# A decoder layer on eight cores: the order of the first loads, the warming matmuls, and the first and last slice in halves

### What is the reference?

```python
mod = (silu(c) @ ada_w + ada_b)[:, None, :]
sh1, sc1, gt1, sh2, sc2, gt2 = split(mod, 6)
h = rms_norm(x, norm1_g) * (1.0 + sc1) + sh1
proj = h @ w_in                       # feeds the three mixers and the gates
...
x = x + gt1 * (merged @ w_out)
h = rms_norm(x, norm2_g) * (1.0 + sc2) + sh2
x = x + gt2 * (conv_gated_mlp_up(h) @ w_down)
```

### What was edited?

The loads of cols and c move from SyncE's queue to ScalarE's, c first; SyncE issues all parts of x ahead of everything else. The load of w_lr and of the first weight tile (gv 0, `load(0)`) moves from in front of the last part of x to behind the first block of ada_w. The 20 matmuls on ones go away. For the first slice of h the modulation is made ahead of the multiplication by n_rstd, and the multiplication, h_hi and the first product of TensorE work in halves of 512 positions. In the last slice of the down projection TensorE finishes the left half of the columns before it begins the right one, and each half is copied when it is complete.

```diff
-WARM = 20
+OUT_PARTS = ((0, 4), (4, 8))
@@ SyncE
-        sp.dma_start(cols[:], a["cols"]).then_inc(s("cols_in"), 16)
-        sp.dma_start(c_row[:], a["c"]).then_inc(s("c_in"), 16)
         for n, (k0, k1) in enumerate(X_PARTS):
-            if n == len(X_PARTS) - 1:
-                sp.dma_start(lr_raw[:], a["w_lr"]).then_inc(s("lr_in"), 16)
-                load(0)
             sp.dma_start(xT[:, k0:k1], a["x"][:, k0:k1]).then_inc(s(f"part_in{n}"), 16)
         for k in range(KD):
             sp.dma_start(ada_first[k], ada_pairs[k]).then_inc(s(f"block_in{k}"), 16)
+            if k == 0:
+                sp.dma_start(lr_raw[:], a["w_lr"]).then_inc(s("lr_in"), 16)
+                load(0)
             if k < 2:
                 load(k + 1)
@@ TensorE
-        for _ in range(WARM):
-            mm(pX[:, HALF:HALF + P], ones[:], ones[:], start=True, stop=True)
...
-            pe.wait_ge(s("h_hi_ready"), k + 1)
+            pe.wait_ge(s("h_hi_ready"), k + 2 if k else 1)
...
-                product(slots[n][0], lr_w, h_hi, k, start=(k == 0))
+                product(slots[n][0], lr_w, h_hi, k, start=(k == 0), second_half=None if k else 2)
...
+            if k < NF - 1:
+                ...
+            else:
+                for m0, m1 in OUT_PARTS:
+                    part = slice(m0 * P, m1 * P)
+                    for n, (x, w) in enumerate(((act_hi, hi), (act_hi, lo), (act_lo, hi))):
+                        ins = mm(pX[:, part], x[:, k, :], w[:, part], start=False, stop=(n == 2))
+                    ins.then_inc(s("down_summed"), 1)
@@ ScalarE
+        act.dma_start(c_row[:], a["c"]).then_inc(s("c_in"), 16)
+        act.dma_start(cols[:], a["cols"]).then_inc(s("cols_in"), 16)
...
+            if k == 0:
+                for hf in range(2):
+                    half = slice(hf * HALF, (hf + 1) * HALF)
+                    act.wait_ge(s("n_ready"), hf + 1)
+                    act_(h_hi[:, 0, half], xT[:, 0, half], ACT.Identity, scale=t, bias=b).then_inc(s("h_hi_ready"), 1)
...
-        act.wait_ge(s("down_used"), NF)
-        for hf in range(2):
-            half = slice(hf * HALF, (hf + 1) * HALF)
-            act_(down_tok[:, half], pX[:, half], ACT.Copy).then_inc(s("tok_copied"), 1)
+        for n, (m0, m1) in enumerate(OUT_PARTS):
+            part = slice(m0 * P, m1 * P)
+            act.wait_ge(s("down_summed"), n + 1)
+            act_(down_tok[:, part], pX[:, part], ACT.Copy).then_inc(s("tok_copied"), 1)
@@ VectorE
         for k in range(KD):
-            TT(xT[:, k, :], xT[:, k, :], n_rstd[:], MUL).then_inc(s("n_ready"), 1)
             if k == 0:
                 modulation(0)
+                for hf in range(2):
+                    half = slice(hf * HALF, (hf + 1) * HALF)
+                    TT(xT[:, 0, half], xT[:, 0, half], n_rstd[:, half], MUL).then_inc(s("n_ready"), 1)
+            else:
+                TT(xT[:, k, :], xT[:, k, :], n_rstd[:], MUL).then_inc(s("n_ready"), 1)
```

More of the change, by code:

```diff
@@ L576, in _ @@
             load_down(k)
-        for hf in range(2):
[L578 to L581, removed]
+        for m0, m1 in OUT_PARTS:
+            sp.wait_ge(s("out_ready"), m1)
+            sp.dma_start(a["out"][m0:m1].rearrange("m p t -> p m t"), out_sb[:, m0:m1]).then_inc(s("out_stored"), 16)
+        sp.wait_ge(s("out_stored"), 16 * len(OUT_PARTS))
     @block.gpsimd
@@ L631, in ends, with product @@
             ins.then_inc(slots[number[name]][1], 1)
-        def product(dst, w, h, k, start=False, stop=False):
+        def product(dst, w, h, k, start=False, stop=False, second_half=None):
             for hf in range(2):
+                if hf and second_half:
+                    pe.wait_ge(s("h_hi_ready"), second_half)
                 ins = mm(dst[:, hf * HALF:(hf + 1) * HALF], w[:, k, :], h[:, k, hf * HALF:(hf + 1) * HALF],
@@ L1028, in _ @@
             hi, lo = down_hi[:, k % DOWN_HI], down_lo[:, k % DOWN]
-            for n, (x, w) in enumerate(((act_hi, hi), (act_hi, lo), (act_lo, hi))):
-                for hf in range(2):
-                    half = slice(hf * HALF, (hf + 1) * HALF)
[L1032 to L1036, removed]
+            if k < NF - 1:
+                for n, (x, w) in enumerate(((act_hi, hi), (act_hi, lo), (act_lo, hi))):
+                    for hf in range(2):
+                        half = slice(hf * HALF, (hf + 1) * HALF)
+                        ins = mm(pX[:, half], x[:, k, :], w[:, half], start=(k == 0 and n == 0), stop=False)
+                ins.then_inc(s("down_used"), 1)
+            else:
+                for m0, m1 in OUT_PARTS:
+                    part = slice(m0 * P, m1 * P)
+                    for n, (x, w) in enumerate(((act_hi, hi), (act_hi, lo), (act_lo, hi))):
+                        ins = mm(pX[:, part], x[:, k, :], w[:, part], start=False, stop=(n == 2))
+                    ins.then_inc(s("down_summed"), 1)
+        for n, (m0, m1) in enumerate(OUT_PARTS):
+            pe.wait_ge(s("tok_copied"), n + 1)
+            for m in range(m0, m1):
                 ins = tr(pY[:, m * P:(m + 1) * P], down_tok[:, m * P:(m + 1) * P], ident[:])
@@ L1078, in _ @@
             t, b = scale1[:, k:k + 1], mod[:, M_SH1 + k:M_SH1 + k + 1]
-            act.wait_ge(s("n_ready"), k + 1)
             act.wait_ge(s("mod_ready"), k + 1)
-            act_(h_hi[:, k, :], xT[:, k, :], ACT.Identity, scale=t, bias=b).then_inc(s("h_hi_ready"), 1)
+            if k == 0:
[4 more added lines that the diff above has]
+            else:
+                act.wait_ge(s("n_ready"), k + 2)
+                act_(h_hi[:, k, :], xT[:, k, :], ACT.Identity, scale=t, bias=b).then_inc(s("h_hi_ready"), 1)
             if k >= 2:
@@ L1949, in _ @@
             down_rest(k)
-        for hf in range(2):
-            dve.wait_ge(s("out_turned"), hf + 1)
-            for m in range(KD // 2 * hf, KD // 2 * (hf + 1)):
+        for n, (m0, m1) in enumerate(OUT_PARTS):
+            dve.wait_ge(s("out_turned"), n + 1)
+            for m in range(m0, m1):
                 STT(out_sb[:, m, :], pY[:, m * P:(m + 1) * P], mod[:, M_GT2 + m:M_GT2 + m + 1], x_q[:, m, HALO:NQ], MUL, ADD
```

### Where does the old version spend its time?

How to read it: one execution, slowest core, us unless ns; L and a number is a source line. 1 busy time by engine, 2 the same in 40 slices (tenths; PEclk the granted TensorE clock), 3 DMA queues, 4 the chain that set the end, 5 groups by cost and what they waited for, 6 DMA issues and landing times.

```text
span 597.9 us, 9217 instructions; the slowest of 8 cores (587.0 to 597.9 us)
## 1 busy us (share of the span) xinstructions
PE 560.3 (94%) x3554; PEld 475.1 (79%) x3554; DVE 393.6 (66%) x939; ACT 204.6 (34%) x334; POOL 47.7 (8%) x78
## 2 busy tenths in 40 slices
PE   7779999889998999998998998999999799999996
PEld 5357888668786877676787776799998799999885
DVE  6799867998774948589688496393233334555692
ACT  4545542412220113324433324413121333333671
POOL 1200000200011000000000000000000002222300
PEclk9979999999997999799998999997999989999999
DMA  8995255411256144224531454769898859998781
GB/s 230 302 333 187 72 147 184 128 36 36 56 176 215 59 116 149 76 84 132 162 141 51 130 140 147 262 219 310 233 306 314 289 192 319 333 329 287 268 317 36
DMA packets 45166, 112.13 MB, mean 188 GB/s; under 512 B 12225, under 2 KB 19521, under 8 KB 44738
## 3 DMA queue, kind: packets, MB, share of 16 engines
q1 hardware_dynamic: 39074, 93.21, 48.4%
q10 hardware_dynamic: 6048, 18.33, 9.4%
HBM read 107.44 MB, written 2.90 MB: 185 GB/s over the span
## 4 chain that ended last, share of the span: by engine, by line
PE 63%; DVE 24%; ACT 6%; DMA 4%; issue 2%; DVEq 0%; ACTq 0%; SPq 0%
PE pB L681 13%; PE pA L681 11%; PE pA L635 11%; PE pX L1032 5%; PE pB L635 4%; DMA w_ring<-in_w_glu 2%; PE pY L717 2%; DVE ada_place L1474 2%; DVE ada_ring L1474 2%; PE pY L970 2%; DVE w_lo L1471 2%; DVE s_V L1644 1%; PE pA L695 1%; PE pX L708 1%; PE pY L635 1%
## 5 line engine op out<-in xcount | busy, mean ns | idle before, releaser
L635 PE MATMUL pA<-h_hi,w_hi 128*128 128x512 f32 x176 | 60.1, 423 | 2.5 <-DVE u_tile L1584 2.5
L635 PE MATMUL pA<-h_hi,w_lo 128*128 128x512 f32 x176 | 56.2, 402 | 0.0
L635 PE MATMUL pA<-h_lo,w_hi 128*128 128x512 f32 x176 | 56.0, 400 | 0.0
L1474 DVE CUSTOM_DVE_ANT_0 ada_ring<-ada_ring,c_bc 128x1024 f32<-128x1024 f32 x32 | 37.9, 1219 | 21.2 <-DMA ada_ring<-in_ada 20.9
L681 PE MATMUL pB<-h,w_ring 128*128 128x130 f32 x352 | 45.2, 283 | 2.8 <-DVE h L1929 2.7
L681 PEld LDWEIGHTS pB<-h,w_ring 128*128 128x128 f32 x352 | 42.7, 197 | 3.7 <-issue 2.9
L681 PE MATMUL pA<-h,w_ring 128*128 128x130 f32 x352 | 44.1, 279 | 0.0
L610 POOL CAST w_hi<-w_ring 128x1024 fp32r<-128x1024 f32 x18 | 21.7, 1208 | 266.5 <-DMA w_ring<-in_w_in 266.4
L681 PEld LDWEIGHTS pA<-h,w_ring 128*128 128x128 f32 x352 | 42.3, 195 | 0.0
L635 PEld LDWEIGHTS pA<-h_hi,w_hi 128*128 128x128 f32 x176 | 31.4, 191 | 11.8 <-issue 3.7
L635 PEld LDWEIGHTS pA<-h_lo,w_hi 128*128 128x128 f32 x176 | 34.0, 193 | 7.7
(11 more groups left out here) (421 smaller groups left out, 1076.3 us busy)
## 6 DMA issues: line engine op xcount, KB each, us to landing
w_ring<-in_w_in SPq DMA_DIRECT2D x52, 512.0 KB, 5.3
w_ring<-in_w_up SPq DMA_DIRECT2D x44, 512.0 KB, 5.7
ada_ring<-in_ada ACTq DMA_DIRECT2D x15, 1024.0 KB, 6.2
down_raw<-in_w_down SPq DMA_DIRECT2D x22, 512.0 KB, 6.3
ada_place<-in_ada SPq DMA_DIRECT2D x7, 1024.0 KB, 23.5
w_ring<-in_w_branch SPq DMA_DIRECT2D x12, 512.0 KB, 7.8
w_ring<-in_w_out SPq DMA_DIRECT2D x8, 512.0 KB, 7.6
xT<-in_x SPq DMA_DIRECT2D x3, 1024.0 KB, 10.8
```

What stands on the lines that cost most here:

```text
L635: ins = mm(dst[:, hf * HALF:(hf + 1) * HALF], w[:, k, :], h[:, k, hf * HALF:(hf + 1) * HALF], start=start, stop=stop)
L1474: return v.tensor_tensor_reduce(out=tile, in0=tile, in1=c_bc[:], scale=1.0, scalar=0.0, op0=MUL, op1=ADD, accum_out=mod_raw[:, n:n + 1])
```

### How long did it take before?

| what | us |
|---|---|
| median of 2 runs | 600.48 (599.3 to 601.66) |
| the profiled execution, its own time | 599.76 |
| its span on the slowest core (core 5) | 597.9 |
| spans of the 8 cores | 587.0 to 597.9 |
| TensorE busy | 560.3 (94%) |
| VectorE busy | 393.6 (66%) |
| ScalarE busy | 204.6 (34%) |
| issue of the first transfer (cols), c, the first part of x | 0.75, 1.21, 1.66 |
| spread of c on TensorE (4 pieces of 512 columns) | 3.57 to 7.31 |
| last matmul of the down projection ends | 591.63 |

### Did it help?

Slower: a run takes 1.6% more time than it did.

The changed kernel is slower: 607.55 us median against 598.88 us of the kernel before on the same chip, a ratio of 1.0162 (95% interval 1.013 to 1.0195). The profiled execution has a span of 605.4 us on its slowest core (core 0) against 597.9 us. The prediction was 600.7 us with a range of 598.0 to 603.2 us.

What follows compares the result with a forecast made beforehand. VectorE's gapless work from 28.81 us, then TensorE from 54.25 us, were taken to bound the kernel, carrying a shifted start to the end. 600.5 + 1.1 - 0.65 = about 600.9 us; predicted 600.7 us, range 598.0 to 603.2 us.

Steps and rivals of the forecast that it cites:

- about 1 us earlier: Start: x arrives about 1 us earlier, since two transfers no longer stand ahead of it.
- the strongest way to a loss: TensorE at half clock through all 28 pieces of the sums (12.18 us become 24), sums ending near 34 us; about 606.5 us.
- The first sums were slower: Start: without the matmuls on ones, the early part of the sums on TensorE runs at half clock; no separate size given.
- near 24 us: Start: the sums on TensorE end near 24 us instead of 26.9 us, a gain that isn't used.
- 30.2 us: Start: VectorE's busy stretch begins at 30.2 us instead of 28.81 us, after the work on gv and two reductions.
- the weights behind the first ada block: Start: gv's weights land after that block, delaying gv's low part on VectorE, so the sums' earlier end isn't used.
- near 25.1 us: Start: landing of gv's weights, followed by a cast of 1.04 us and about 0.45 us to the low part.
- the two reductions of the first ada block: Start: last work on VectorE ahead of its busy stretch, taken as about 2.4 us.
- The term for the start: Later start of VectorE's busy stretch, carried to the end: +1.1 us, as overlapping casts of GpSimd may fall otherwise.
- The end of the kernel: The last sum's first half is complete some 0.7 us early, its copy (0.61 us) hides under the last matmuls: -0.65 us.

### Why was the prediction wrong?

**The main cause: cols came late.** The change sends the 158 KB of cols over ScalarE's queue beside 4 MB of x on SyncE's. cols took 10.75 us from its issue to its landing, where it took 2.5 us with nothing ahead of it. VectorE's first operation moved from 3.30 to 12.09 us. Behind it stands a row of small operations, each waiting for the last, and then the add of two squared slices that the sums need. In the kernel before this row had 1.61 us to spare, which the 8.79 us of delay used up. Some 1.9 us came on top: so late, the row ran beside GpSimd's work on the weights, and three of its operations took 0.48, 0.94 and 0.89 us, where each took 0.17 us before:

```profile
23.32 0.46 POOL L600 TENSOR_TENSOR lr_w<-lr_raw,lr_w 128x128 fp32r<-128x128 f32 x1
23.33 0.48 DVE L1405 TENSOR_SCALAR e<-e 128x16 f32<-128x16 f32 x1
23.72 1.04 POOL L607 CAST w_hi<-w_ring 128x1024 fp32r<-128x1024 f32 x1
23.84 0.94 DVE L1406 CAST e_int<-e 128x16 int32<-128x16 f32 x1
...
25.87 1.07 POOL L607 CAST w_hi<-w_ring 128x1024 fp32r<-128x1024 f32 x1 [1.11 <-DMA w_ring<-in_w_in]
...
26.07 0.89 DVE L1450 TENSOR_TENSOR cc<-e,ph 128x16 f32<-128x16 f32 x1
```

In the kernel before GpSimd's first such work began at 19.96 us, behind the start of the add. (That GpSimd made these three longer is read from the times, not tested.) So 8.79 - 1.61 + 1.9 = 9.08 us: the add went from 18.66 to 27.74 us. VectorE's multiplication of x moved by 9.8 us, from 28.81 to 38.60 us, and the end of the stage, the first transposes of the attention, by 8.78 us, from 81.94 to 90.72 us.

Three runs show that cols is the cause. With cols alone back in front of x the ratio is 1.0013. With the two small loads moved alone in the kernel before it is 1.0098. With x held until cols has landed, cols takes 2.29 us over the same queue and the ratio is 1.0033. The slowest core is another one in each execution, so here are the medians of its eight cores (us; the ratio is to the kernel before on the same chip):

| kernel | VectorE's first operation | add of squares | first multiplication of x | end of the stage | ratio |
|---|---|---|---|---|---|
| before | 3.3 | 18.1 | 28.0 | 81.4 | 1 |
| changed | 12.1 | 27.7 | 38.8 | 90.9 | 1.0162 |
| before, the two small loads moved alone | 12.1 | 27.5 | 36.5 | 88.6 | 1.0098 |
| changed, cols alone put back | 3.4 | 17.4 | 29.9 | 82.5 | 1.0013 |
| changed, x held until cols has landed | 3.6 | 19.1 | 32.0 | 84.8 | 1.0033 |
| changed, cols and the weights put back | 3.4 | 17.6 | 27.8 | 80.8 | 0.997 |

**The step that failed.** The prediction took the two small loads out of the way of x and booked only the gain, "about 1 us earlier". It had no term for where those loads went: that cols would share the engines with x, and that VectorE's row of small operations starts from it. The trace of before had both numbers, had they been looked for: 1.61 us of slack at the add, and DMA engines near full from 5 us on, while x came in (stretch, length, TensorE busy, granted clock, DMA share, GB/s):

```profile
5.00:6.00 1.00, 1.00 (x2) 1.00 0.93 311
6.00:7.00 1.00, 1.00 (x2) 1.00 1.05 336
```

The end of the stage lies at 90.72 us in the changed kernel and at 82.07 us with cols alone put back in front of x: that gap in the sum was worth 8.65 us, more than every term that was in it.

How the engines share is seen in the DMA queues after (packets, MB, share of the 16 engines; q1 carries SyncE's loads, x first, and q10 c and cols), first from 1.0 to 12.1 us, then in two stretches of it, 1.0 to 5.0 us and 6 to 10 us:

```profile
q1 hardware_dynamic: 371, 2.78, 86.5%
q10 hardware_dynamic: 146, 0.17, 6.3%
```

```profile
q1 hardware_dynamic: 141, 1.10, 81.0%
q10 hardware_dynamic: 2, 0.00, 0.3%
```

```profile
q1 hardware_dynamic: 111, 0.84, 82.1%
q10 hardware_dynamic: 110, 0.13, 14.8%
```

While cols moved 0.17 MB, SyncE's queue moved 2.78 MB through the same engines. The delay has two parts. Up to 5 us, 3.7 us after its issue, no packet of cols had moved, while 1.10 MB of x had; with x held its first packets moved within 1.2 us of the issue. From 6 to 10 us about as many packets of either queue moved, 111 and 110, but one of x's queue holds about 7.6 KB and one of cols about 1.2 KB. Why cols got nothing until 5 us, no run shows. The Trainium skill, page "DMA: Bandwidth & Descriptors", section "Issuing engines are not separate DMA queues", says that transfers of ScalarE, SyncE and GpSimd end up on the same 16 DMA engines and interleave, and that a second issuing engine only saves issue time. The trace agrees: 2.29 us alone, 10.75 us beside x.

**The clock was a follower, not the cause.** The prediction named as the strongest way to a loss that TensorE would stay at half clock through all sums, and priced it at 606.5 us. That the measured 607.55 us lies close to that is chance. The first sums were slower, as forecast: 16 pieces took 9.82 us, where they took 7.03 us with the matmuls on ones in place and only the small loads moved. The granted clock reads 1.00 there (14 to 24 us), so these rows don't show why. It cost nothing, as these sums still ended 4.99 us before the add let the rest go on. The last three slices were slower too, but for another reason: TensorE was idle from 24 to 29 us, waiting for the late add, and the granted clock fell. In the windows after (stretch, length, TensorE busy, granted clock, DMA share, GB/s):

```profile
24.00:26.00 2.00, 0.03 (x1) 1.00 0.90 323
26.00:29.00 3.00, 0.00 (x0) 0.55 0.95 298
29.00:31.00 2.00, 1.98 (x3) 0.50 0.97 335
31.00:33.00 2.00, 2.00 (x4) 0.50 1.02 301
33.00:36.00 3.00, 3.00 (x8) 0.98 0.99 371
```

A granted clock of 0.50 is the lower of the two levels, 1.2 GHz. The last three slices took 7.44 us (7.09 to 8.41 us over the eight cores). With cols back in front and still no matmul on ones there was no such wait, and these slices took 5.42 us, so on the slowest core 2.0 us of the loss are the clock's. The missing matmuls on ones aren't needed for it: with the two small loads moved alone, and these matmuls in place, the slices took 5.42 us on six cores and 7.11 us on two.

**What held once cols was in time.** With cols alone back in front, the sums ended at 24.03 us (forecast: near 24 us). VectorE multiplied the first slice of x at 29.33 us (29.9 us by the median of the cores), where the forecast was 30.2 us. That the weights behind the first ada block take back what the earlier sums give was right: with w_lr and the weights of gv back in their place as well, that multiplication came at 27.64 us, and the kernel was a little faster than before, ratio 0.997 (0.9945 to 0.9995). That 30.2 us came so near was in part luck, as two sizes inside it were off and partly cancelled: the cast of gv's high part began at 23.50 us, where the forecast had its weights land near 25.1 us, and the two reductions of the first ada block took 3.1 us instead of 2.4 us. The term for the start was +1.1 us against the kernel before; at the end of the stage it was +0.13 us on the slowest cores and +1.1 us by the medians of the eight.

**The end of the kernel.** Forecast -0.65 us, measured -0.68 us: from the last matmul to the end of the span 5.59 us, before 6.27 us. The copy of the left half hides under the last matmuls, as foreseen.

**What stays open.** Start and end add up to 8.78 - 0.68 = 8.1 us on the slowest cores and to 9.4 - 0.7 = 8.7 us by the medians of the eight, and the median times differ by 8.67 us. The ratio's interval (7.8 to 11.7 us) holds all three; the spans of the two profiled executions differ by 7.5 us. The split between the late cols and the clock rests on one execution each of kernels that differ in more than that, and the changed kernel itself didn't run on the chip of the experiments.

### What carries over to other kernels?

A small load moved to another engine's queue wasn't out of the way of a big one here: with both in flight, 158 KB took 10.75 us instead of 2.5 us. Before such a move, look at who waits first for the small load, how much slack lies on that row, and what the row runs beside when it comes late. In this kernel the load that many small operations wait for had to go first, and the big transfer behind it paid little: with cols ahead of x again the ratio is 1.0013.

### What was not expected of the hardware?

Holding x back cost less than the time it was held. With x issued at 3.60 us, after cols had landed, ScalarE began the first square at 8.87 us; with cols ahead of x on one queue and x issued at 1.21 us it began at 8.00 us. So 2.39 us of later issue became 0.87 us (1.0 us by the medians of the eight cores). The cause wasn't tested.
